# Gate and x0 projections moved into the spectral stage of a hybrid attention and long-convolution block

### What does this kernel compute?

```python
h = modulate(rmsnorm(x, norm_mix_pre[layer]), sh_mix, sc_mix)
q, k, v, hy, gl = split_proj(h @ w_in_l + b_in_l)     # 512, 512, 512, 1536 and 2048 columns
y_na = neighbourhood_attention(axial_rope(q), axial_rope(k), v, q, k_c, v_c, na_rpb[layer])
x0, x1, v = jnp.split(dwconv(hy, conv_w, conv_b), HYENA_ORDER + 1, axis=-1)
y_hy = x0 * long_conv(x1 * v, k_circ, skip)           # by FFT over 4096 points
g_na, g_hy = jnp.split(jax.nn.sigmoid(gl), N_BRANCHES, axis=-1)
merged = (g_na * (y_na @ w_o_na) + g_hy * (y_hy @ w_o_hy)) @ w_out
x = x + g_mix * rmsnorm(merged, norm_mix_post[layer])
h = modulate(rmsnorm(x, norm_ffn_pre[layer]), sh_ffn, sc_ffn)
x = x + g_ffn * rmsnorm(conv_ffn(h, *ffn_params), norm_ffn_post[layer])
```

### What does the change do?

Four x0 chunks and sixteen gate chunks are made in the spectral stage. The core's own 260 columns of x are loaded again, scaled and shifted there, and each chunk of 128 output columns is eight plain fp32 matmuls of 260 columns, against weights that are loaded unsplit into two slots. One chunk follows each transform from the second on, and the last five follow the last transform. The transforms have two pairs of banks in place of three. The local stage keeps keys, values and queries; the 64 modulation pieces are spread over its jobs 2 to 21; the x0 convolution stands ahead of the key rotation, and the queries' partner rows are fetched after the last job. Several tensors are placed elsewhere in memory.

```diff
...
-    PAIRS = 3
+    PAIRS = 2
+    NQ = REACH
+    WQ, QB = 2, 2
+    columns = [("x0", n) for n in range(KH)] + [("gate", n) for n in range(2 * KD)]
...
+        x_own, w_own = sb("x_own", [P, KD, NQ]), sb("w_own", [P, WQ, KD, P])
+        pick, col = sb("pick", [P, 2, P]), sb("col", [P, 3, KD])
+        own = ps("own", [P, QB, BANK])
...
+        pick_in, own_in, cols, spread, own_scaled, own_done, own_mm, own_out = (
+            sem(n) for n in ("pick_in", "own_in", "cols", "spread", "own_scaled", "own_done", "own_mm", "own_out"))
+        w_own_in = [sem(f"w_own_in{b}") for b in range(WQ)]
...
+        def columns_after(n):
+            if n == 0:
+                return range(0)
+            return range(n - 1, n) if n < len(work) - 1 else range(n - 1, len(columns))
...
-            for i in range(3, HALVES):
-                sp.wait_ge(spec_mm, 2 * made["half", i - 3])
-                sp.dma_start(kc[:, i % 3, :, :], d["kc"][i].rearrange("s p c -> p s c")).then_inc(kc_in[i % 3], 16)
+            def load_columns(j):
+                kind, m = columns[j]
+                if j >= WQ:
+                    sp.wait_ge(own_mm, j - WQ + 1)
+                sp.dma_start(w_own[:, j % WQ, :, :], d["w_in"][(X00 if kind == "x0" else GATE0) + m]).then_inc(w_own_in[j % WQ], 16)
+            for j in range(WQ):
+                load_columns(j)
+            for n, (kind, i) in enumerate(work):
+                if kind == "half" and i + 3 < HALVES:
+                    sp.wait_ge(spec_mm, 2 * (n + 1))
+                    sp.dma_start(kc[:, i % 3, :, :], d["kc"][i + 3].rearrange("s p c -> p s c")).then_inc(kc_in[i % 3], 16)
+                for j in columns_after(n):
+                    if j + WQ < len(columns):
+                        load_columns(j + WQ)
...
+            def project(j):
+                pe.wait_ge(w_own_in[j % WQ], 16 * (j // WQ) + 16)
+                if j >= QB:
+                    pe.wait_ge(own_out, j - QB + 1)
+                for k in range(KD):
+                    if j == 0:
+                        pe.wait_ge(own_done, k + 1)
+                    last = nc.tensor.matmul(own[:, j % QB, 0:NQ], w_own[:, j % WQ, k, :], x_own[:, k, :], start=(k == 0), stop=(k == KD - 1))
+                last.then_inc(own_mm, 1)
...
+            pe.wait_ge(pick_in, 16)
+            near = HALF_WIN - REACH_AT
+            nc.tensor.matmul(own[:, QB - 1, 0:near], pick[:, 0, :], core.rs[:, ds(REACH_AT, near)], start=True, stop=True)
+            nc.tensor.matmul(own[:, QB - 1, near:NQ], pick[:, 1, :], core.rs[:, 0:NQ - near], start=True, stop=True).then_inc(spread, 1)
...
+                for j in columns_after(n):
+                    if j == QB - 1:
+                        pe.wait_ge(own_scaled, KD)
+                    project(j)
...
+            def own_columns(j):
+                kind, m = columns[j]
+                act.wait_ge(own_mm, j + 1)
+                if kind == "x0":
+                    nc.scalar.activation(core.x0_proj[:, m, :], own[:, j % QB, 0:NQ], ACT.Identity,
+                                         bias=vec[:, VEC["b_in"] + X00 + m:VEC["b_in"] + X00 + m + 1]).then_inc(own_out, 1)
+                else:
+                    nc.scalar.activation(core.gates[:, m, :], own[:, j % QB, 1:LOCAL + 1], ACT.Sigmoid,
+                                         bias=vec[:, VEC["b_in"] + GATE0 + m:VEC["b_in"] + GATE0 + m + 1]).then_inc(own_out, 1)
+            act.dma_start(pick[:, :, :], d["pick"][:, 0:2, :]).then_inc(pick_in, 16)
+            act.dma_start(x_own[:, :, :], d["xw"][:, :, ds(REACH_AT, NQ)].rearrange("k p t -> p k t")).then_inc(own_in, 16)
...
+                if n == 0:
+                    act.wait_ge(cols, 3)
+                    for k in range(KD):
+                        act.wait_ge(own_scaled, k + 1)
+                        nc.scalar.activation(x_own[:, k, :], x_own[:, k, :], ACT.Identity, bias=col[:, 1, k:k + 1]).then_inc(own_done, 1)
+                for j in columns_after(n):
+                    own_columns(j)
...
+            nc.vector.tensor_scalar(col[:, 2, :], core.mod[:, SC_MIX:SC_MIX + KD, 0], 1.0, None, ALU.add).then_inc(cols, 1)
+            nc.vector.tensor_copy(col[:, 1, :], core.mod[:, SH_MIX:SH_MIX + KD, 0]).then_inc(cols, 1)
+            dve.wait_ge(cols, 2)
+            nc.vector.tensor_tensor(col[:, 0, :], col[:, 2, :], vec[:, VEC["mix_pre"]:VEC["mix_pre"] + KD], ALU.mult).then_inc(cols, 1)
+            dve.wait_ge(own_in, 16)
+            dve.wait_ge(spread, 1)
+            dve.wait_ge(cols, 3)
+            for k in range(KD):
+                nc.vector.scalar_tensor_tensor(x_own[:, k, :], x_own[:, k, :], col[:, 0, k:k + 1], own[:, QB - 1, 0:NQ], ALU.mult, ALU.mult
+                                               ).then_inc(own_scaled, 1)
...
-        x0_proj = sb("x0_proj", [P, 2, NQ])
+        x0 = sb("x0", [P, KH, LOCAL])
...
-        order = [K0 + n for n in range(KH)] + [V0 + n for n in range(KH)] + [Q0 + n for n in range(KH)] + [X00 + n for n in range(KH)] + [
-            GATE0 + n for n in range(2 * KD)]
-        jobs = ([("k", n) for n in range(KH)] + [("v", n) for n in range(2 * KEY_TILES)] + [("q", n) for n in range(KH)]
-                + [("x0", n) for n in range(KH)] + [("gate", n) for n in range(2 * KD)])
-        first_of = {kind: min(n for n, job in enumerate(jobs) if job[0] == kind) for kind in ("k", "v", "q", "x0", "gate")}
+        order = [K0 + n for n in range(KH)] + [V0 + n for n in range(KH)] + [Q0 + n for n in range(KH)]
+        jobs = ([("k", n) for n in range(KH)] + [("v", n) for n in range(2 * KEY_TILES)] + [("q", n) for n in range(KH)])
+        first_of = {kind: min(n for n, job in enumerate(jobs) if job[0] == kind) for kind in ("k", "v", "q")}
...
-        pieces = {j: range(2 * j - 2, min(2 * j, PIECES)) for j in range(1, PIECES // 2 + 1)}
-        sums_at = {KD // 2 * (g + 2): g for g in range(GROUPS)}
+        at_job = [PIECES * max(j - 1, 0) // (len(jobs) - 2) for j in range(len(jobs))]
+        pieces = {j: range(at_job[j - 1], at_job[j]) for j in range(1, len(jobs))}
...
-                if j in sums_at:
-                    if sums_at[j] == 0:
-                        pe.wait_ge(ones_set, 1)
-                        pe.wait_ge(scaled, 2 * KD)
-                    modulation(sums_at[j])
+                if j == KH:
+                    pe.wait_ge(ones_set, 1)
+                    pe.wait_ge(scaled, 2 * KD)
+                if j > KH:
+                    for g in range(at_job[j - 2] // KD if j > KH + 1 else 0, at_job[j - 1] // KD):
+                        modulation(g)
+            modulation(GROUPS - 1)
...
-                if j == first_of["x0"]:
-                    act.wait_ge(evac, j)
-                    act.wait_ge(rotated, KH)
-                    partners(q_partner, q, qp_in)
...
+            act.wait_ge(evac, len(jobs))
+            act.wait_ge(rotated, KH)
+            partners(q_partner, q, qp_in)
...
+            for n in range(KH):
+                x0_conv(n)
...
+            core.raw["kv"], = views(("kv", [P, KH * WIN + KEY_TILES * D_ATTN]))
+            core.low["kv"], = views(("kv_lo", [P, KH * WIN + KEY_TILES * D_ATTN], F32R))
+            core.x1, core.ffn_hi, core.ffn_lo, core.rs_mix, core.col = views(
+                ("x1", [P, KD, LOCAL]), ("ffn_hi", [P, KD, LOCAL], F32R), ("ffn_lo", [P, KD, LOCAL], F32R), ("rs_mix", [P, 2, LOCAL]), ("col", [P, 4, KD]))
             core.u = sb(s, "u", [P, KH, SEQ + 2])
             filter_phase(nc, core)
-            core.u_own = sb(s, "u_own", [P, KH, LOCAL])
+            core.u_own = core.y_hy = sb(s, "u_own", [P, KH, LOCAL])
             hyena_input_phase(nc, core)
 
-            core.y_hy = core.u[:, :, :].rearrange("p c t -> p (c t)")[:, 0:KH * LOCAL].rearrange("p (c t) -> p c t", t=LOCAL)
+            core.gates = sb(s, "gates", [P, 2 * KD, LOCAL])
+            core.x0_proj = sb(s, "x0_proj", [P, KH, REACH])
+            core.y_na = core.x0_proj[:, :, 0:LOCAL]
             hyena_phase(nc, core)
-        sb(ctx, "y_hy", [P, KH, LOCAL])
-        with ExitStack() as s:
-            core.gates = sb(s, "gates", [P, 2 * KD, LOCAL])
-            core.x0 = sb(s, "x0", [P, KH, LOCAL])
-            core.y_na = core.x0
+            core.low["kx"], core.low["q"], core.low["q_rot"] = views(*((f"{name}_lo", shape, F32R) for name, shape in KEPT))
             with ExitStack() as t:
-                for name, shape in KEPT:
+                core.raw["kx"] = sb(t, *KEPT[0])
+                core.x_ctx, = views(("x_ctx", [P, KD, CTX]))
+                for name, shape in KEPT[1:]:
                     core.raw[name] = sb(t, name, shape)
                 local_phase(nc, core)
-            with ExitStack() as t:
-                for name, shape in KEPT:
-                    core.low[name] = sb(t, f"{name}_lo", shape, F32R)
                 attention_phase(nc, core)
-            core.x1 = sb(s, "x1", [P, KD, LOCAL])
```

(29 more changed lines are left out.)

### What does the profiler show before the change?

How to read it: one execution, slowest core, us unless ns; L and a number is a source line. 1 busy time by engine, 2 the same in 40 slices (tenths; PEclk the granted TensorE clock), 3 DMA queues, 4 the chain that set the end, 5 groups by cost and what they waited for, 6 DMA issues and landing times. The chain is left out here.

```text
span 1148.6 us, 13293 instructions; the slowest of 8 cores (1134.8 to 1148.6 us)
## 1 busy us (share of the span) xinstructions
PE 905.2 (79%) x5170; PEld 725.4 (63%) x5170; DVE 770.3 (67%) x910; ACT 420.2 (37%) x616; POOL 495.0 (43%) x236
## 2 busy tenths in 40 slices
PE   5668469999987765357989979389876769999895
PEld 1123137888863322137989979348765769999895
DVE  5769779895654999948256795647767258888102
ACT  0378543211112211005212344415543447666332
POOL 0136611010000777721311458613254729888583
PEclk9897859999997888667989999769988979999898
DMA  6975633110003100017456885102243416666461
GB/s 177 310 255 157 195 128 110 37 37 19 1 1 128 43 23 0 0 29 237 122 157 209 278 254 160 47 21 73 89 151 92 143 63 178 185 182 185 129 183 54
DMA packets 51367, 139.06 MB, mean 121 GB/s; under 512 B 6173, under 2 KB 10789, under 8 KB 49191
## 3 DMA queue, kind: packets, MB, share of 16 engines
q1 hardware_dynamic: 38375, 113.96, 32.7%
q10 hardware_dynamic: 12930, 24.27, 7.1%
HBM read 129.67 MB, written 5.77 MB: 118 GB/s over the span
## 5 line engine op out<-in xcount | busy, mean ns | idle before, releaser
L1027 POOL TENSOR_TENSOR ring_w_lo<-ring_w_raw,ring_w_hi 128x1024 fp32r<-128x1024 f32 x80 | 194.2, 2436 | 78.0 <-ACT ring_w_hi L1022 77.7
L1027 POOL TENSOR_TENSOR loc_w_lo<-loc_w_raw,loc_w_hi 128x1024 fp32r<-128x1024 f32 x32 | 80.4, 2521 | 129.0 <-ACT loc_w_hi L1022 128.8
L1022 ACT ACTIVATE ring_w_hi<-ring_w_raw 128x1024 fp32r<-128x1024 f32 x80 | 84.4, 1057 | 76.3 <-DMA ring_w_raw<-in_w_down 36.3
L134 PE MATMUL hyin_acc<-hyin_act_hi,hyin_w_hi 128*128 128x512 f32 x256 | 100.8, 394 | 10.3 <-DVE hyin_act_lo L695 10.3
L134 PE MATMUL up_acc<-ffn_hi,ring_w_hi 128*128 128x258 f32 x352 | 100.8, 286 | 7.1 <-DVE ffn_lo L2015 5.6
L135 PE MATMUL hyin_acc<-hyin_act_lo,hyin_w_hi 128*128 128x512 f32 x256 | 100.3, 392 | 0.0
L136 PE MATMUL hyin_acc<-hyin_act_hi,hyin_w_lo 128*128 128x512 f32 x256 | 100.2, 392 | 0.0
L136 PE MATMUL up_acc<-ffn_hi,ring_w_lo 128*128 128x258 f32 x352 | 99.3, 282 | 0.0
L135 PE MATMUL up_acc<-ffn_lo,ring_w_hi 128*128 128x258 f32 x352 | 99.2, 282 | 0.0
L134 PE MATMUL loc_acc<-loc_win_hi,loc_w_hi 128*128 128x260 f32 (+1 forms) x256 | 80.2, 313 | 15.7 <-POOL loc_w_lo L1027 9.8
L1337 DVE SCALAR_TENSOR_TENSOR loc_wm_and_sum<-loc_wm_and_sum,cond 128x512 f32<-128x512 f32 x56 | 62.7, 1119 | 39.5 <-DMA loc_wm_and_sum<-in_w_mod 35.7
(11 more groups left out here) (362 smaller groups left out, 2663.4 us busy)
## 6 DMA issues: line engine op xcount, KB each, us to landing
ring_w_raw<-in_w_up SPq DMA_DIRECT2D x44, 512.0 KB, 3.8
loc_w_raw<-in_w_in SPq DMA_DIRECT2D x32, 512.0 KB, 5.2
loc_wm_and_sum<-in_w_mod ACTq DMA_DIRECT2D x64, 256.0 KB, 4.4
ring_w_raw<-in_w_down SPq DMA_DIRECT2D x22, 512.0 KB, 3.7
filt_wm<-in_w_mod SPq DMA_DIRECT2D x8, 1024.0 KB, 19.5
filt_xs<-in_x SPq DMA_DIRECT2D x8, 1024.0 KB, 14.3
ring_w_raw<-in_w_merge SPq DMA_DIRECT2D x14, 512.0 KB, 3.7
u<-in_x SPq DMA_DIRECT2D x6, 1024.0 KB, 5.3
```

The costliest lines, as they stand in the source:

```text
L134: nc.tensor.matmul(out, w_hi, x_hi, start=first, stop=False)
L1022: self.nc.scalar.activation(self.hi[:, slot, :, :], self.raw[:, slot, :, :] if there is None else there, ACT.Copy).then_inc(self.hi_done, 1)
L1027: self.nc.gpsimd.tensor_tensor(self.lo[:, slot, :, :], self.raw[:, slot, :, :] if there is None else there, self.hi[:, slot, :, :].bitcast ...
```

### How fast was the old version?

| what | before |
|---|---|
| measured time, median of 3 | 1150.95 us |
| the profiled execution's own time (span of its slowest core, core 3) | 1148.6 us |
| spans of the eight cores in it | 1134.8 to 1148.6 us |
| TensorE matmul busy | 905.2 us (79%) |
| VectorE busy | 770.3 us (67%) |
| ScalarE busy | 420.2 us (37%) |
| GpSimd busy | 495.0 us (43%) |

### Did it help?

The edit cost 1.5% of the run time.

The changed kernel took 1174.89 us (median of 5 runs, 1157.53 to 1234.77); its ratio to the kernel before is 1.0146, 95% interval 1.0094 to 1.0197. The kernel before took 1151.85 us beside it (median of 5). It is slower by about 1.5%, where 1114 us had been forecast. In the two longest of the five runs (1221.43 and 1234.77 us) the cores of one die or of both had a lower clock throughout; they are left out of the ratio, which takes in the 1157.53 us run, so it is less than the 2.0% between the medians.

What follows compares the result with a forecast made beforehand. VectorE was taken to pace the spectral stage, TensorE the local stage before, and modulation pieces with the work behind them the local stage after. 1151 + 10 (spectral) - 47 (local) = 1114 us, range 1100 to 1128.

Steps and rivals of the forecast that it cites:

- 47 us off it: Local stage: queries end near 652 us, pieces near 668, the work behind them at 680 us against 727 before; -47 us.
- 1.5 us each: Local stage: after six modulation pieces gone by 580 us, 58 more at 1.5 us each end near 668 us.
- the rate of a stretch of the kernel before: Local stage: 36 pieces landed in 60 us with four slots, 1.67 us each; the best stretches looked like 1.4.
- +10 us: Spectral stage: claimed growth from scaling at the start, waits with two pairs of banks, and chunks left at the end.
- 4 for scaling the rows of x: Start of the spectral stage: VectorE first scales eight rows of x at 0.49 us, about 4 us.
- 4 for waits in the loop: Spectral stage: some waits show with two pairs of banks in place of three; 4 us taken.
- 2 at the end: End of the spectral stage: five chunks left with two weight slots may hold the inverse by 2 us.
- a chunk took TensorE 3.7 us: Spectral stage: a chunk of 260 columns is 16 records of about 0.23 us, 3.7 us.
- its rival: Spectral stage: TensorE at half clock for added chunks, a pair about 30 us, kernel 1214 us; called unlikely, slower given 0.05.
- 16.3 us of TensorE's work: Spectral stage, per pair of transforms: transforms, transposes and two chunks make TensorE about 16.3 us, as much as VectorE has.
- 0.05 for slower: Whole kernel: chance given to slower; faster got 0.93 and within 0.2% got 0.02.

### Why was the prediction wrong?

It forecast 1114 us (1100 to 1128) and a gain of 3%; the kernel took 1174.89 us, 1.5% more than before over the runs that the ratio takes in. Of the 61 us between forecast and time, 42 lie in the local stage, 4 in the spectral stage's growth (medians of the cores), and the 15 that are left are near the 17 us by which the one run without cores at a lower clock was shorter; no run shows them apart. What made it slower and not only less fast: the spectral stage grew by 13.8 us (by 33 us on the slowest core) and the local stage gave back 4.9.

**The main cause: the local stage kept its length.** The prediction took 47 us off it, with the 64 pieces of modulation weights coming in at 1.5 us each. The stage went from 213.7 to 208.8 us (medians of the eight cores), 4.9 us less. TensorE did lose 48.9 us of busy time there on one core, and spent 48.7 us of that stage waiting, in eight waits, for VectorE to weigh the pieces that it sums; before, that wait was 3.1 us. This is the step that failed: the prediction took the pieces at the rate of a stretch of the kernel before and put at nothing the wait of TensorE, which sums each group in line with its products. The sum had stood four jobs behind the issue of the group's last pieces, and stands one job of 2.9 us behind it now, less than the 3.6 us that a piece takes to land. While TensorE waits no job ends, and ScalarE issues pieces only behind a finished job: the 64 issues took 141 us, 2.2 us each and not 1.5 (1.63 once the sums were put later, so the 1.5 was a little low as well). With the sums alone put two jobs later, the local stage took 173.7 us and the kernel 0.9752 of the time before (0.9707 to 0.9796), against 1.0081 for the changed kernel in the next runs: 3.3%, 38 us, most of the missing 42. That is 2.5% less than before, so the move of the twenty chunks does pay once the sums stand later. With five slots for the pieces in place of four the waits stayed (48.4 us) and the kernel took 1.0084, so the order of work held the stage and not the room for the pieces.

**The spectral stage: a term mis-sized, and its parts wrong.** The prediction gave it +10 us: 4 for scaling the rows of x, 4 for waits in the loop, 2 at the end. It grew by 13.8 us (163.3 to 177.1, medians), nearly all at its start: 12.9 us ahead of VectorE's first product of spectra, 1.2 in the loop, nothing behind it (medians). On one core VectorE was idle for 13.8 us until the core's own rows of x had come (before, 10.9 us until the first transform), and behind that the third transform stood in TensorE's order behind the first chunk: the first product of spectra came 35.7 us into the stage and not 22.8. With the scaling alone moved it still came at 35.1 us; with the first chunk moved behind the third transform as well it came at 27.6 us and the kernel took 1.0029 of the time before, 6 us less than the changed one, though the stage's median was only 2 us shorter: the loop and the end took back the rest. On cores with a high clock the loop ran nearly as before (117.8 us from the first to the last product, 116.6 before) and a chunk took TensorE 3.7 us, as forecast.

**The clock, on some cores.** The prediction had a lower clock only as its rival, and there as half: "if TensorE is granted half its clock". Half did not come. Cores 0 and 1 were granted 0.80 over the loop, the others 0.96 to 1.00. The forecast had 16.3 us of TensorE's work beside 16.4 us of VectorE's, and so no room for any clock under full: at 0.80 a pair of transforms took 18.0 us, the loop took 131 us and not 118, and the spectral stages of those two cores 196.4 and 198.0 us where the others took 170 to 178. The two stages together grew by 28 to 30 us on these cores and by 4 to 11 us on the other six, and the slowest core sets the time. The one execution in which every core had 0.88 to 0.89 over the program took 1157.53 us, 17 us under the median. With half of each chunk's matmuls left out no core's spectral stage was over 176.6 us and the kernel took 1.0033 of the time before, yet the cores still had only 0.89 to 0.93 in that stretch. What lowers the clock is open, and it is not shown to be the change: the kernel before, run again beside the experiments, took 1166.6 and 1165.27 us in place of 1151, with its cores at 0.85 to 0.89 over the program where they had had 0.885 to 0.900.

**The chances.** 0.05 for slower was too little where one stage had two engines within 0.1 us of each other and the other stage a chain through three engines, priced by a rate seen while the sums stood four jobs behind the issues.

### What carries over to other kernels?

When work is taken from an engine, look for what was paced by that work: here loads were issued behind each job and summed in line one job later, and the four jobs between had hidden their latency. Put a consumer in an in-order engine as many jobs behind its producer as the whole way (issue, landing, weighing) takes at the new pace; the move by two jobs was worth 38 us, a fifth slot nothing. And do not fill an engine to the last tenth of a microsecond beside the one that sets the pace: at a granted clock of 0.80 it took 18.0 us where the other needed 16.4. Nor put its first new job, in line, ahead of old work when it needs a load that has just been issued: moved behind the third transform it let the first product come 8 us earlier.

### What did the runs show of the hardware?

On some cores TensorE's granted clock had a steady level between its two levels of 1.2 and 2.4 GHz. On core 1 of the changed kernel it read 0.81 in each of seven stretches between 386 and 530 us while TensorE had no gap (two of them below, with start and end, length, busy times of the engines, granted clock, DMA share and GB/s; before that, in 366 to 386 us, with gaps, 0.70).

```profile
406.00:426.00 20.00, 20.00 (x62) 12.52 (x61) 17.65 (x12) 6.10 (x9) 11.94 (x6) 0.81 0.35 104
...
466.00:486.00 20.00, 20.00 (x65) 13.32 (x64) 18.94 (x11) 4.13 (x6) 14.09 (x6) 0.81 0.17 52
```

It was not always that level. When the changed kernel was run again, cores 2 and 3 had no gap either between 386 and 520 us and read 0.81 to 0.93 from stretch to stretch, as here on core 2:

```profile
446.00:466.00 20.00, 20.00 (x72) 13.49 (x71) 17.77 (x12) 5.10 (x7) 15.35 (x6) 0.93 0.21 68
...
506.00:520.00 14.00, 14.00 (x54) 11.74 (x53) 9.25 (x9) 1.43 (x3) 6.54 (x2) 0.81 0.24 75
```

The Trainium skill, page "TensorE: Matmul & The Clock Gate", section "Seeing it yourself", tells of a peak-current limit that takes a whole die to 13/16 of the full clock, 81.2%, once a third core of the die runs dense matmuls. By that page the trace's 0.81 would be this limit, and the level agrees. The reach does not, and here the measurement decides: cores 0 and 1 had 0.80 over 365 to 508 us while core 2 of the same die had 0.98 and core 3 had 0.97. In another run of the changed kernel cores 4 and 5 were the ones below the rest (0.862 and 0.864 over the program, against 0.885 to 0.895 on six others), so in these two it came on a pair of cores and not the same pair. Nor was it tied to the spectral stage: in the profiled run cores 6 and 7 had 1.00 and 0.97 over 365 to 500 us and 0.87 from 770 to 1100 us, where the other six had 0.90 to 0.93 and the kernel before 0.93 to 0.94.

The length of a chunk followed the clock: 16 records of a plain product of 260 columns took 3.67 us on core 2 and 4.44 us on core 1, a ratio of 0.83.
